# A streaming-encoder block: step inputs moved into the k job, q's rotary tables elsewhere, S5's outputs and the wider ring two steps of v sooner

**Profiler page.** How to read it: one execution, slowest core, us unless ns; L and a number is a source line. 1 busy time by engine, 2 the same in 40 slices (tenths; PEclk the granted TensorE clock), 3 DMA queues, 4 the chain that set the end, 5 groups by cost and what they waited for, 6 DMA issues and landing times.

```text
span 739.4 us, 9268 instructions; the slowest of 8 cores (726.5 to 739.4 us)
## 1 busy us (share of the span) xinstructions
PE 705.0 (95%) x3522; PEld 578.2 (78%) x3522; DVE 526.2 (71%) x562; ACT 416.1 (56%) x510; POOL 130.8 (18%) x236
## 2 busy tenths in 40 slices
PE   7999999999999996999989999999998999989995
PEld 4878888888888785888868788888787887767764
DVE  3542599597698855245889788887982355979886
ACT  4564753443323545577774566647373346757774
POOL 4888882000000010010000000004101000102100
PEclk9999999999999998999999999999998999999998
DMA  7699758567579999678865786879987769999993
GB/s 235 216 292 300 242 185 216 191 199 247 207 194 296 312 299 323 216 268 285 281 239 181 270 290 221 284 257 291 291 262 231 263 194 320 333 315 332 341 337 135
DMA packets 71373, 192.06 MB, mean 260 GB/s; under 512 B 23456, under 2 KB 23584, under 8 KB 71072
## 3 DMA queue, kind: packets, MB, share of 16 engines
q1 hardware_dynamic: 62144, 162.19, 68.9%
q0 software_dynamic: 6016, 21.40, 8.9%
q10 hardware_dynamic: 3168, 7.87, 2.7%
HBM read 174.13 MB, written 17.30 MB: 259 GB/s over the span
## 4 chain that ended last, share of the span: by engine, by line
PE 70%; DMA 14%; DVE 10%; ACT 3%; issue 2%; ACTq 0%; DVEq 0%; SPq 0%; POOL 0%; POOLq 0%
PE psum L1610 21%; PE psum L1611 20%; PE psum L1612 20%; DMA raw<-in_wstream 7%; DVE rests L1195 4%; DMA more_raw<-in_wstream 3%; PE psum L1825 2%; DMA raw<-in_xT 2%; PE psum L1841 2%; DMA m_ring<-m3d 1%; ACT heads L921 1%; ACT state L989 1%; DVE mt L1409 1%; DMA raw<-in_xrow 1%; PE psum L1924 1%
## 5 line engine op out<-in xcount | busy, mean ns | idle before, releaser
L1195 DVE TENSOR_TENSOR rests<-raw,heads 128x1024 fp32r<-128x1024 f32 (+1 forms) x224 | 267.9, 1221 | 167.4 <-ACT heads L921 164.6
L921 ACT ACTIVATE heads<-raw 128x1024 fp32r<-128x1024 f32 (+1 forms) x224 | 234.1, 1052 | 194.8 <-PE psum L1612 101.5
L1610 PE MATMUL psum<-heads,x_hi 128*128 128x512 f32 x360 | 144.6, 402 | 10.7 <-ACT state L989 5.8
L1611 PE MATMUL psum<-heads,x_lo 128*128 128x512 f32 x360 | 141.9, 394 | 0.0
L1612 PE MATMUL psum<-rests,x_hi 128*128 128x512 f32 x360 | 141.9, 394 | 0.0
L1610 PE MATMUL psum<-x_hi,heads 128*128 128x512 f32 x256 | 101.1, 395 | 1.6 <-DVE rests L1195 1.6
L1612 PE MATMUL psum<-x_lo,heads 128*128 128x512 f32 x256 | 99.8, 390 | 0.0
L1611 PE MATMUL psum<-x_hi,rests 128*128 128x512 f32 x256 | 99.6, 389 | 0.0
L1610 PEld LDWEIGHTS psum<-heads,x_hi 128*128 128x128 f32 x360 | 68.5, 190 | 29.0 <-ACT state L989 6.2
L1612 PEld LDWEIGHTS psum<-rests,x_hi 128*128 128x128 f32 x360 | 68.5, 190 | 14.6
L1611 PEld LDWEIGHTS psum<-heads,x_lo 128*128 128x128 f32 x360 | 68.6, 191 | 13.4
(11 more groups left out here) (238 smaller groups left out, 1039.8 us busy)
## 6 DMA issues: line engine op xcount, KB each, us to landing
raw<-in_wstream SPq DMA_DIRECT2D x208, 512.0 KB, 5.9
more_raw<-in_wstream SPq DMA_DIRECT2D x32, 512.0 KB, 18.2
raw<-in_xrow SPq DMA_DIRECT2D x28, 512.0 KB, 5.9
raw<-in_xT SPq DMA_DIRECT2D x16, 512.0 KB, 6.4
turned<-u_stage SPq DMA_DIRECT2D x16, 256.0 KB, 6.8
m2d<-m_stage ACTq DMA_DIRECT2D x8, 512.0 KB, 3.7
m3d<-m_stage POOLq DMA_DIRECT2D x8, 512.0 KB, 7.9
u_ring<-turned POOLq DMA_DIRECT2D x8, 512.0 KB, 6.7
```

What stands on the lines that cost most here:

```text
L921: A.activation(heads[:, n % HEADS_RING, 0:tiles, :], src[:, 0:tiles, :], ACT.Copy).then_inc(head_ready, 1)
L1195: V.tensor_tensor(rests_of[raw_place(e)][:, 0:tiles, :], src[:, 0:tiles, :], hi[:, 0:tiles, :], ALU.subtract).then_inc(rest_ready, 1)
L1610: T.matmul(bank, a_hi, b_hi, start=first, stop=False)
L1611: T.matmul(bank, a_lo, b_hi, start=False, stop=False)
```

**Old kernel.**

- time, median of 3 runs: 741.58 us (740.83 to 757.03)
- the profiled execution: its time, its span: 741.15 us, 739.4 us
- PE busy: 705.0 us, 95%
- DVE, ACT busy: 526.2 us, 416.1 us
- granted TensorE clock, 275 to 300 us, 300 to 370 us: 0.86, 1.00
- DMA share, 275 to 300, 562 to 605, 605 to 640 us: 0.99, 0.67, 0.99
- issue to landing of xi_sb and dmat_sb: 5.0 us, 4.9 us

**Reference program.**

```python
h = rms_norm(x, norm_pre[l])
proj = h @ w_in[l]
u_s, z_s, q, k, v, z_r, gl_s, gl_r = jnp.split(proj, SPLIT_IDX, axis=-1)
y_s = s5_mixer(u_s, ...) * jax.nn.silu(z_s)          # complex diagonal scan, GELU, half-GLU
y_r = retention(q, k, v) * jax.nn.silu(z_r)          # rotary q and k, chunkwise state
m = (jax.nn.sigmoid(gl_s) * (y_s @ w_proj_s5[l])
     + jax.nn.sigmoid(gl_r) * (y_r @ w_proj_ret[l]))
x = x + rms_norm(m @ w_out[l], norm_post[l])
```

**Modification.** S5's eight step inputs are taken at windows 41 to 46 (two each in 41 and 42) where they began 3 steps behind window 39; three of TensorE's steps of its own move one window sooner. q's rotary products go to other memory, and the loads of S5's output matrices (m3) go in plain order. S5's outputs start at v step 2 where they started at v step 4, the g columns are turned at v step 11 where it was 13, and the wider ring starts at entry 216 where it started at 224; the last of its eight further places still waits for v step 13. In the own outputs the matmuls of a pair of heads change order.

```diff
             if job == 4:
-                add_owns((0, 1, 2), ((), (0, 1), (2, 3, 4), (5, 6, 7), (8, 9, 10, 11), (12, 13, 14, 15), (16, 17, 18, 19), (20, 21, 22, 23))[i])
+                add_owns((0, 1, 2), ((), (0, 1, 2), (3, 4, 5), (6, 7, 8), (9, 10, 11), (12, 13, 14, 15), (16, 17, 18, 19), (20, 21, 22, 23))[i])
             if job == 5:
...
 
-WIDE_AT = RAW_RING * -(-next(e for e, entry in enumerate(ENTRIES) if entry[3] > nth("v", 13) + RAW_RING // 2) // RAW_RING)
+WIDE_AT = RAW_RING * -(-next(e for e, entry in enumerate(ENTRIES) if entry[3] > nth("v", 11) + RAW_RING // 2) // RAW_RING)
 
...
 TURN_AT = {window_at(n): j for j, n in enumerate((21, 22, 23, 26, 27, 29, 30, 31))}
-STEP_IN_AT = {t: j for j, t in enumerate([window_at(39) + 3] + [window_at(n) for n in range(41, 48)])}
+STEP_IN_AT = {t: j for j, t in enumerate(window_at(n) + own for n, own in ((41, 0), (41, 2), (42, 0), (42, 2), (43, 1), (44, 1), (45, 1), (46, 1)))}
 T_W = window_at(47)
...
 K_REST_AT = {T_W + 3: (0, 1), T_M: (2, 3), T_M + 3: (4,), T_M + 5: (5, 6)}
-SCAN_AT = {**{window_at(44 + n): (n,) for n in range(4)},
+SCAN_AT = {**{window_at(43 + n): (n,) for n in range(4)},
            **{nth("m", n): parts for n, parts in ((5, (4,)), (6, (5,)), (9, (6,)), (10, (7,)), (12, (8, 9, 10, 11)), (13, (12, 13, 14, 15)))}}
...
 
-Y_AT = {V_STEPS[4 + n]: range(2 * n, 2 * n + 2) for n in range(8)}
-G_COLUMNS_AT = V_STEPS[13]
+Y_AT = {V_STEPS[2 + n]: range(2 * n, 2 * n + 2) for n in range(8)}
+G_COLUMNS_AT = V_STEPS[11]
 YS_TURN_AT = {T_WR + 9: 0, T_WR + 12: 1}
...
         rate_tmp = more("rate_tmp", [P, GROUPS])
+        SF = slab[0]
         scan_re = more("scan_re", [P, SCAN_LEVELS, 2, 32])
...
         q_row = at("q_row", KZ + 6144, [P, QK])
-        q_cos = at("q_cos", KZ + 8192, [P, 2 * HEADS, HALF_QK])
-        q_sin = at("q_sin", KZ + 10240, [P, 2 * HEADS, HALF_QK])
+        q_cos = at("q_cos", ROPE, [P, 2 * HEADS, HALF_QK])
+        q_sin = at("q_sin", SF, [P, 2 * HEADS, HALF_QK])
         dmat_sb = at("dmat_sb", X + 12288, [P, 2, COLS])
...
 
-        more_raw_at = [UR, UR + 4096, UR + 8192, UR + 12288, KZ + 8192, S5 + 12288, S5 + 45056, S5 + 49152]
+        more_raw_at = [UR, UR + 4096, UR + 8192, UR + 12288, KZ + 8192, S5 + 12288, S5 + 49152, S5 + 45056]
         raw_of = ([raw[:, r] for r in range(RAW_RING)]
...
                 return ENTRIES[raw_before(e)][3]
-            return V_STEPS[13] if e >= WIDE_AT else -1
+            return V_STEPS[11] if e >= WIDE_AT else -1
 
...
                     sp.wait_ge(y_full, 8)
-                    sp.wait_ge(step_done, V_STEPS[13] + 1)
+                    if raw_place(e) == RAW_RING + MORE_RAW - 1:
+                        sp.wait_ge(step_done, V_STEPS[13] + 1)
                 src = {"x": xT, "w": wstream, "r": xrow, "s": xrow}[source][index]
...
 
-                    pool.wait_ge(q_rotated, 1)
+                    pool.wait_ge(step_done, nth("m", 14) + 1)
                 if j == 0:
...
                 pool.wait_ge(stored, 4 * 16)
-            for j in (0, 2, 1, 3, 4, 5, 6, 7):
+            for j in range(8):
                 load_m3(j)
...
                 dve.wait_ge(own_taken, own_order(own_job("q")))
+                dve.wait_ge(k_own_ready, 1)
+                dve.wait_ge(scan_done, 1)
                 rotate(q_row[:, :].rearrange("p (g d) -> p g d", d=HALF_QK), q_cos, q_sin, q_row[:, :], PAST, q_rotated)
...
                         pe.wait_ge(norm_spread, 2)
-                    if job == 5:
-                        pe.wait_ge(state_act, 4 * step_inputs_before(t))
                     if job >= 3:
...
 
-                pe.wait_ge(u_taken, 4 if sums_at(t)[0] == "k" else 3)
+                pe.wait_ge(u_taken, 4)
                 if j:
...
                 for a in range(4):
+                    banks = [psum[:, 1 + par, P * a:P * a + P] for par in range(2)]
                     for par in range(2):
                         hd = 2 * a + par
+                        T.matmul(banks[par], s_dec[:, par, P * a:P * a + P], v_row[:, V_HEAD * hd:V_HEAD * hd + V_HEAD], start=True, stop=False)
+                    for par in range(2):
                         rows = slice(64 * par, 64 * par + 64)
-                        bank = psum[:, 1 + par, P * a:P * a + P]
-                        T.matmul(bank, s_dec[:, par, P * a:P * a + P], v_row[:, V_HEAD * hd:V_HEAD * hd + V_HEAD], start=True, stop=False)
-                        done = T.matmul(bank, q_xi[rows, a, :], ret_state[rows, a, :], start=False, stop=True)
+                        done = T.matmul(banks[par], q_xi[rows, a, :], ret_state[rows, a, :], start=False, stop=True)
                 done.then_inc(o_full, 1)
```

**Forecast.** TensorE, busy 705.0 of 739.4 us, was taken as the bound, so time moves only with its waits, the half-speed matmuls behind them and its transfers. Terms -3 + 0 + 8 - 4 = +1 gave 742.5 us, range 735 to 750.

**Outcome.** New time over old: 1.0181, so slower.

The changed kernel took 756.08 us (median of 4 runs, 751.64 to 761.08). Its ratio to the kernel before is 1.0181, with a 95% interval of 1.0097 to 1.0265: slower by 1.8%, which is 13.4 us of 741.58; whether by more than 2% the interval leaves open. Disturbed runs are left out of every ratio, so this one rests on three runs of the changed kernel and two of the kernel before. The prediction was 742.5 us with a range of 735 to 750.

A forecast was written before the change was run, and what follows sets the result against it.

The forecast's parts named there:

- The late tables: Before the retention's scores: xi issued about 593.5 us, landing 5 us later; PE stands 7 us plus 1.5 slow clock, plus 8.
- The tail: End of the kernel, which waited for transfers about 4 us: gets that back as weights keep coming meanwhile, minus 4 us.
- The sc wait against the m3 wait: S5's outputs, two v steps sooner: a new 2.5 us wait for copies into sc replaces 2.7 us on m3, about 0.
- The k job: S5's step inputs: ACT-copy wait dropped, 2.5 us of wait and 1.5 slow clock won, 1 given back, minus 3 us.
- The wider ring sooner: Ring starts one turn of eight tiles sooner, putting xi and dmat behind the first wide tile and zr's load.

**Why the prediction was wrong.**

The main cause of the loss is the order of SyncE's loads. With the wider ring begun at entry 216, the decay tables dmat and xi hang behind its first tile, which waits for the turned g columns, and behind the load of the gate zr, which waits for v step 11. xi was issued at 601.8 us where it was issued at 584.5 us before, and TensorE stood 7.5 to 10.9 us on the eight cores before the retention's scores. With the tables alone put ahead of that tile, the ratio to the kernel before fell from 1.0181 to 1.0072, 1.1% or some 8 us of the 13.4. Measured in one set, in two kernels that both take S5's step inputs at their old windows, the same move took it from 1.0135 (1.0086 to 1.0185) to 1.0033 (1.0006 to 1.0061).

The second cause, some 7 us, is the copy of the scanned states into sc, which S5's outputs read. With it placed one step sooner besides, the ratio fell from 1.0072 (1.0044 to 1.0101) to 0.9980 (0.9951 to 1.0008). These two edits take back the whole loss.

Step by step:

- **The late tables, put at plus 8 us: right in mechanism, too small in size.** The prediction read from the load list that zr would come ahead of the tables and hold them until v step 11 was done, and put 7 us of standing and 1.5 us of slow clock on it. The trace has that order. The standing was 7.5 to 10.9 us, the most on the slowest core, where xi took 8.6 us to land and not 5. Behind it TensorE ran at a granted clock of 0.50 for 5 to 7.5 us on the eight cores, so that some 2.5 to 3.7 us are lost (an estimate, half of each stretch). Together that is 10 to 13.5 us.
- **The tail, minus 4 us: about right.** The prediction took it that weights keep coming while TensorE stands, and they do: from 562 us on, waits for them were 0.9 to 3.3 us over the eight cores in the changed kernel, and 4.0 to 5.8 us with the tables early. A stall of 10 to 13.5 us that is worth 8 us net has given back some 2 to 5 us. So the two terms, plus 4 us together in the prediction, were 8 us together, and the missing 4 us lie in the size of the stall.
- **The sc wait against the m3 wait, "about 0": the step that failed.** The prediction set a new wait of 2.5 us for sc against the 2.7 us wait of S5's outputs for their matrices (m3) that goes. The sc wait was 4.5 to 6.5 us on the eight cores, and mending it was worth 0.9%, some 7 us. There are two errors in it.

  First, the size. The 2.5 us came from one core's trace of before, where the copies into sc ended 2.4 us behind the time at which TensorE would now come; read the same way, the eight cores before give 2.4 to 4.3 us. After, on the slowest core, the copies ended at 557.2 us and TensorE had come at 550.8 us. VectorE had stood 2.9 to 5.0 us for weights on the eight cores ahead of these copies, against 0.9 to 2.8 us before. It did so too with the step inputs at their old windows (2.3 to 5.4 us), and with the outputs, g columns and ring as before (2.4 to 4.5 us), so neither of these parts is needed for it. All three kernels issue two loads of m3 together at the end of the scan where the kernel before issued one, and on the slowest cores the DMA share from 540 to 550 us was 1.01 after against 0.79 before; that these loads held up the weights was not tried alone.

  Second, the offset. The m3 wait was also gone (0.5 us at most) in the kernel whose outputs started at v step 4 as before, so its going does not pay for the outputs' new wait.

  The slow clock was left out on both sides and doesn't explain the miss: behind the sc wait the clock was 0.50 for 4.7 us on the slowest core after, and behind the m3 wait of 2.7 us it was 0.50 for 6 us on the slowest core before.
- **The k job, minus 3 us: not shown.** This is the term for S5's step inputs taken at windows 41 to 46, without the wait for ScalarE's copies. With this part, q's tables and m3's order alone the ratio was 0.9973 (0.9939 to 1.0008), that is 2 us faster with 0 inside the interval, and this includes the m3 wait that went. The 5.8 us wait for ACT's state went, and a wait of 3.4 to 10.2 us for m2, the matrices of the step inputs, came, where the prediction allowed 1 us for the closer spacing. The load of m2 and u for the third group can only go once the first group is done, and m2 took 10 us to land on the slowest core after. When the rest of the change is there the pairs lean the other way (1.0181 with the new step inputs, 1.0135 without, and 1.0072 against 1.0033 with the tables early), but both pairs of intervals overlap, so whether it gains or costs stays open.
- **The wider ring sooner.** The prediction gave it no term of its own. With the tables in time, the ring begun at entry 216 gave 1.0072 and begun at entry 224 gave 1.0084, in two sets and with overlapping intervals, so no gain or cost of it can be seen.

With minus 2 us for the k job's part, plus 8 for the tables net and plus 7 for sc the sum is plus 13 us, near the 13.4 us of the ratio. That is no independent proof: the 8 and the 7 are two steps down from that same ratio, and only the minus 2 was measured apart. With 8 net for the tables and minus 2 for the k job, 750 us, the upper end of the range, leaves some 2 us for sc.

SyncE stood at one wait and issued none of the loads behind it, 13.6 us between two issues, while the DMA share fell to 0.14. In the Trainium skill, "DMA: Bandwidth & Descriptors", section "Anatomy of one DMA — SWDGE (gpsimd) path", any semaphore wait happens on the issuing sequencer before dispatch, and the DMA engines do not wait on semaphores. The trace agrees: the standing shows as a gap between SyncE's issues.

**What to carry to other kernels.**

When loads are hung onto entries of one issuing queue, moving the point where a ring changes also moves each small load that is placed by it: print the new order of issues with the wait of each, and look for a short, urgent load behind a wait it has nothing to do with. When a consumer is moved two steps sooner, look at where its producer stands in the other engine's order, and on every core. Here sc's data was there 22 us before its copy began, and moving the copy one step sooner was worth some 7 us, when the wait on the slowest core was 6.5 us and the half-speed stretch behind it 4.7 us.

**What the hardware showed that was not expected.**

The slow clock behind a wait was a larger term than the 1.5 us allowed for. After 6.5 us of standing, matmuls of 512 columns started 0.43 us apart from 559 to 562 us; after 10.9 us the granted clock was 0.50, 1.2 GHz, for the next 5 us. A short wait can leave as much behind: in the kernel before, the four cores that waited 2.3 to 4.3 us for m3 ran at 0.50 for 3 to 6 us behind it, and the four that waited 0.4 to 1.9 us stayed at 1.00. The length of the wait alone doesn't decide it: with sc copied sooner, one core fell to 0.50 after a wait of 1.9 us and another stayed at 1.00 after 2.2 us. The Trainium skill describes a kernel whose TensorE falls to its lower clock in each wait for a DMA and starts the next tile slowly, in "TensorE: Matmul & The Clock Gate", section "HAM oscillation — how this bites in real kernels"; the rows agree for the waits for sc and for q_xi in the changed kernel, on all eight cores.

A load of 256 KB took 8.6 us on DMA engines that had just been nearly idle (share 0.14), longer than the 5.0 us it took at a share of about 0.7 before. What differs is what went out with it: 1 MB of zr and dmat was issued in the 1.4 us ahead of it, and six further tiles in the 4.5 us behind it. With the tables put ahead of the first further tile and of zr it took 3.5 to 4.7 us on the eight cores.
